# Smaller conv weight slabs, a moved down projection, and the final gain on ScalarE

## The edit

The 1536 KB slab of the three conv projections becomes three slabs of 512 KB, each freed after its projection. In the FFN, the down projection of the group before the last comes behind all units of the last group. In the final norm ScalarE multiplies the gain into `RH` after the square, and the product with the reciprocal root is a plain tensor-tensor product, 6 of 16 of them on GpSimd.

```diff
--- before.py
+++ after.py
@@ -505,7 +505,8 @@
     for j in range(4):
         ring.add(w_r[j], KC, 256)
     for j in range(8):
-        ring.add(w_conv[j], 3, KC, 128)
+        for u in range(3):
+            ring.add(w_conv[j][:, u * KC * 128:(u + 1) * KC * 128], KC, 128)
     for j in range(8):
         ring.add(w_out[j], KC, 256)
     for j in range(2):
@@ -530,18 +531,22 @@
                 ring.add(w_xo[h - 1, n], 4, 1024)
     for n in range(2):
         ring.add(w_xo[3, n], 4, 1024)
-    di = 0
+    fd_at = [0]
+    for f0, f1 in FG:
+        fd_at.append(fd_at[-1] + (f1 - f0) // 2)
+
+    def add_down(gi):
+        ng = FG[gi][1] - FG[gi][0]
+        for n in range(fd_at[gi], fd_at[gi + 1]):
+            ring.add(w_fd[n], ng, 4096 // ng)
+
     for gi, (f0, f1) in enumerate(FG):
-        ng = f1 - f0
-        if gi == 0:
-            ring.add(w_fgu[f0], 2, KC, 128)
-        for c in range(f0 + 1, f1):
+        for c in range(f0 + (gi > 0), f1 + (gi + 1 < len(FG))):
             ring.add(w_fgu[c], 2, KC, 128)
-        if gi + 1 < len(FG):
-            ring.add(w_fgu[f1], 2, KC, 128)
-        for q in range(ng // 2):
-            ring.add(w_fd[di], ng, 4096 // ng)
-            di += 1
+        if gi + 2 < len(FG):
+            add_down(gi)
+    add_down(len(FG) - 2)
+    add_down(len(FG) - 1)
     ring.limit = 3
     ring.pump()
     with nc.allow_non_contiguous_dma(reason="small constant loads"):
@@ -938,19 +943,20 @@
                         TS(RB[:, 8 + jj, :], t_[:, :], glan[:, jj:jj + 1], MUL)
                     yield
         for jj in range(8):
-            i, w = ring.get()
             for u in range(3):
+                i, w = ring.get()
                 for ci, (a, b) in enumerate(C3):
                     bank = pa[:, ci, 0:b - a]
-                    S.mms([(bank, w[:, u, k, :], RA[:, k, a:b], k == 0, k == KC - 1) for k in range(KC)])
+                    S.mms([(bank, w[:, k, :], RA[:, k, a:b], k == 0, k == KC - 1) for k in range(KC)])
                     if u == 0:
                         TT(t1[:, a:b], bank, rstd2[:, a:b], MUL)
                     elif u == 1:
                         TT(t3b[:, a:b], bank, rstd[:, a:b], MUL)
                     else:
                         TT(t1[:, a:b], bank, t1[:, a:b], MUL)
+                    if ci == 2:
+                        ring.free(i)
                     if u == 2 and ci == 2:
-                        ring.free(i)
                         tails(utl[:, jj, :], t1)
                         A_(t2[:, :], t1[:, :], AF.Copy, scale=convw[:, 2, jj:jj + 1])
                         taps(t2, t1, convw, jj, pcc[:, jj, :].rearrange("p (s r) -> p s r", s=16))
@@ -1342,7 +1348,9 @@
             fgu(fc)
         if gi + 1 < len(FG):
             fgu(f1)
+        if gi + 2 < len(FG):
             down(gi)
+    down(len(FG) - 2)
     S.store('sp', o_ffn.rearrange("p (j r) -> p j r", j=FC), gtl[:, :, :])
 
     f0, f1 = FG[-1]
@@ -1362,7 +1370,7 @@
 
         def ys(d4):
             for dm in range(4 * d4, 4 * d4 + 4):
-                STT(RH[:, dm, a:b], RH[:, dm, a:b], gains[:, 4, dm:dm + 1], rl[:, a:b], MUL, MUL)
+                TT(RH[:, dm, a:b], RH[:, dm, a:b], rl[:, a:b], MUL, eng='pool' if dm in (2, 5, 8, 10, 13, 15) else 'dve')
             S.store('sp', y_r[:, 4 * d4:4 * d4 + 4, a:b], RH[:, 4 * d4:4 * d4 + 4, a:b])
         return ys
 
@@ -1385,6 +1393,7 @@
             else:
                 A_(s_[:, 0:n], RH[:, dm, a:b], AF.Square)
                 TT(acc[:, a:b], acc[:, a:b], s_[:, 0:n], ADD, eng='pool')
+            A_(RH[:, dm, a:b], RH[:, dm, a:b], AF.Copy, scale=gains[:, GI['fin'], dm:dm + 1])
             if dm == 6 and pend is not None:
                 ys = fin(*pend)
             if dm in (7, 9, 11, 13) and ys is not None:
```

## What the kernel has to compute

```python
def mixer(...):
    proj = xn @ w_in                       # bg, cg, vc: three conv projections of width 1024
    yc, conv_new = causal_conv(cg * vc, conv_prev, conv_w)
    conv_out = bg * yc
    ...                                    # GLA heads with a recurrent state
    out = jnp.concatenate([conv_out, o], axis=-1) @ w_out

def conv_ffn(hn, prev, w_g, w_u, c_w, c_b, w_d):
    gc, new_prev = causal_conv(hn @ w_g, prev, c_w)
    return (jax.nn.silu(gc + c_b) * (hn @ w_u)) @ w_d, new_prev

y = rmsnorm(h, norm_final)                 # h * rsqrt(mean(h*h) + EPS) * gain
```

## The kernel as it stood

| what | value |
|---|---|
| median of 3 runs | 2225.39 us (2221.05 to 2344.08) |
| profiled execution | 2222.16 us |
| span of the slowest core | 2221.1 us |
| spans of the 8 cores | 2202.6 to 2221.1 us |
| PE (TensorE) busy | 2015.6 us, 91% |
| DVE (VectorE) busy | 954.2 us, 43% |
| ACT (ScalarE) busy | 473.3 us, 21% |
| POOL (GpSimd) busy | 293.6 us, 13% |
| chain that ended last, by engine | PE 82%; DMA 9%; DVE 4%; ACT 3% |

### Its profile

One profiled execution on the slowest core, in us unless ns is written; L12 is line 12 of the kernel. 1 busy time (PEld: TensorE's weight loads), 2 busy tenths in 40 slices (PEclk: granted clock), 3 DMA queues, 4 the chain that ended last, 5 costly groups with the idle time before them and its releaser, 6 DMA issues.

```text
span 2221.1 us, 33502 instructions; the slowest of 8 cores (2202.6 to 2221.1 us)
## 1 busy us (share of the span) xinstructions
PE 2015.6 (91%) x13822; PEld 1294.0 (58%) x13822; DVE 954.2 (43%) x1446; ACT 473.3 (21%) x753; POOL 293.6 (13%) x280
## 2 busy tenths in 40 slices
PE   3768998879999999799977999999999999999995
PEld 1547777545665665355544666666666666666653
DVE  4543311335663332155656454433434334433447
ACT  4544211211331221111134201101101101100132
POOL 1000000001111000000014212102201201111243
PEclk9879999989999999899989999999999999999997
DMA  9334875766246745979883343344334433443324
GB/s 242 82 100 72 162 126 108 167 163 168 60 77 140 169 74 101 165 140 159 158 163 58 58 76 68 66 76 77 69 65 76 76 71 64 76 76 69 66 51 162
DMA packets 45334, 233.22 MB, mean 105 GB/s; under 512 B 4816, under 2 KB 11520, under 8 KB 25344
## 3 DMA queue, kind: packets, MB, share of 16 engines
q0 software_dynamic: 24144, 170.37, 43.4%
q1 hardware_dynamic: 21040, 60.71, 8.3%
HBM read 378.47 MB, written 22.96 MB: 181 GB/s over the span
## 4 chain that ended last, share of the span: by engine, by line
PE 82%; DMA 9%; DVE 4%; ACT 3%; issue 2%; POOL 0%; SPq 0%; DVEq 0%; ACTq 0%; POOLq 0%
PE pa L154 47%; PE pb L154 30%; PE pc L154 3%; PE pd L154 2%; DMA s_ws<-w_xv 2%; DMA s_stg<-x_all 2%; DMA s_ws<-w_xq 2%; DVE s_RH L406 1%; DVE s_RH L394 1%; DMA s_ws<-w_conv 1%; DMA s_ws<-w_xo 1%; DMA o_mv<-s_ostg 1%; DMA s_stgp<-x_pre 1%; DMA s_ws<-w_v 0%; ACT s_scr L387 0%
## 5 line engine op out<-in xcount | busy, mean ns | idle before, releaser
L154 PE MATMUL pa<-s_RA,s_ws 128*128 128x364 bf16 x4464 | 723.2, 319 | 31.0 <-DMA s_ws<-w_conv 14.2
L154 PEld LDWEIGHTS pa<-s_RA,s_ws 128*128 128x128 bf16 x4464 | 431.7, 97 | 291.9 <-issue 44.2
L154 PE MATMUL pb<-s_RA,s_ws 128*128 128x364 bf16 x2384 | 390.6, 320 | 8.1 <-DVE s_gs L402 4.6
L154 PE MATMUL pa<-s_RB,s_ws 128*128 128x364 bf16 (+2 forms) x2112 | 349.7, 322 | 24.6 <-DVE s_RH L394 17.0
L154 PEld LDWEIGHTS pb<-s_RA,s_ws 128*128 128x128 bf16 x2384 | 232.7, 98 | 150.7 <-issue 16.1
L154 PEld LDWEIGHTS pa<-s_RB,s_ws 128*128 128x128 bf16 x2112 | 206.7, 98 | 155.4 <-issue 38.1
L154 PE MATMUL pb<-s_RB,s_ws 128*128 128x364 bf16 (+2 forms) x1536 | 252.8, 319 | 6.0 <-DVE s_RH L394 2.2
L394 DVE TENSOR_TENSOR s_RH<-pa,s_RH 128x364 f32<-128x364 f32 (+3 forms) x224 | 161.9, 725 | 137.2 <-PE pa L154 127.6
L154 PEld LDWEIGHTS pb<-s_RB,s_ws 128*128 128x128 bf16 x1536 | 149.4, 97 | 97.1 <-issue 9.3
L394 DVE TENSOR_TENSOR s_gs<-pb,s_rstdf 128x1092 f32<-128x1092 f32 x43 | 55.7, 1296 | 261.8 <-PE pb L154 261.8
L406 DVE SCALAR_TENSOR_TENSOR s_cc<-s_gs,s_cf,s_cc 128x1027 f32<-128x1027 f32 (+3 forms) x176 | 125.1, 771 | 68.5 <-ACT s_cc L387 68.5
(11 more groups left out here) (364 smaller groups left out, 1626.3 us busy)
## 6 DMA issues: line engine op xcount, KB each, us to landing
s_ws<-w_fgu POOLq DMA_DIRECT2D x44, 1024.0 KB, 9.0
s_ws<-w_fd POOLq DMA_DIRECT2D x22, 1024.0 KB, 9.0
s_ws<-cache_mem_k POOLq DMA_DIRECT2D x16, 1024.0 KB, 13.2
s_ws<-cache_mem_v POOLq DMA_DIRECT2D x16, 1024.0 KB, 11.3
s_ws<-w_conv POOLq DMA_DIRECT2D x8, 1536.0 KB, 12.1
s_stg<-x_all SPq DMA_DIRECT2D x8, 1092.0 KB, 17.8
s_RH<-x_all SPq DMA_DIRECT2D x16, 546.0 KB, 26.4
s_ws<-w_xk POOLq DMA_DIRECT2D x8, 1024.0 KB, 10.9
```

The source lines that it names most:

```text
L154: last = pe.matmul(o, lhsT=l, rhs=r, start=st, stop=sp, skip_group_check=True)
```

## Expected

The prediction took TensorE to bound the kernel, its matmuls being 82% of the chain that ended last. Gains of 16 + 5 + 11 = 32 to 33 us from some 2223 us gave 2190 us, between 2174 and 2206 us.

## Measured

New time over old: 0.9919, so faster.

The changed kernel takes 2205.19 us (median of 5 runs, 2203.87 to 2521.22) against 2223.09 us for the kernel before on the same chip: a ratio of 0.9919, 95% interval 0.9902 to 0.9937. The time lies in the range that was given (2174 to 2206 us), at its edge: 18 us were gained where 33 were forecast, and only the width of the range, 16 us to either side, takes that in.

A forecast was written before the change was run, and what follows sets the result against it.

The forecast's parts named there:

- The final norm: Last chunk: gains on ScalarE and 6 of 16 products on GpSimd take over a third off VectorE; 11 us gained.
- The conv weights: Conv slabs of one unit fit into gaps, load a slab earlier, TensorE's stop goes: 16 us gained.
- The strongest way to a slower kernel: Small conv loads queue behind other transfers, each of three parts waited for: 40 us for 13.5 us, about 2234 us.
- The down projection: Last FFN group: the 4.29 us wait for GpSimd's product goes, and about 1 us of slow matmuls; 5 us gained.

## Review

### Why the forecast was half right

Main cause. The gain of 18 us comes from two stops of TensorE that are gone: 14.1 us where it had waited for the first conv weights, and 5.2 us at the last down projection (means over 8 cores). With the conv slabs alone the kernel took 2209.0 us, where the kernel before took 2221.57 us in the same series; with the norm put back as it was, the changed kernel kept its gain (2205.74 us, a ratio of 0.9926 to the kernel before, against 0.9919 for the whole change). The final norm, from which 11 us were forecast, brought nothing: its stretch, from the first summing of squares on TensorE to the end, went from 62.2 to 63.3 us.

- The conv weights, forecast at 16 us (13.5 us of waiting and 2.5 us at the lower clock): right in mechanism, 14.1 us measured. A slab of one unit goes out when any slab ahead of it is freed, the first at 435.2 us and not at 471.7 us, which is two slabs of the r projection earlier and not one (they are freed 17 us apart), and on none of the 8 cores does anything wait for one. The wait had been 11.3 to 14.5 us depending on the core, 12.85 us in the mean, so the core that was read was one of the longer ones.
- The strongest way to a slower kernel, small loads that are each waited for, did not come: no wait at all, with a median landing of 6.3 us.
- The down projection, forecast at 5 us: right, 5.2 us. Between the kernel with the conv slabs alone and the one with the conv slabs and the moved down projection, its stretch differs by 4.5 us. A wait of 1.76 us for an eviction, which the forecast did not have, came in place of the 4.29 us for GpSimd, and the slow first matmuls went.
- The final norm is the step that failed: the forecast was that VectorE loses over a third of its work to GpSimd, whose products take 0.83 us beside it, as though the two engines ran independently. They do not. In the last chunk ten products on VectorE beside six on GpSimd took 7.81 us; with all sixteen on VectorE they took 6.32 us. TensorE's wait for the last sums, forecast to fall from 10.23 to some 4 us, rose to 11.80 us. Run freely side by side the two shares would have taken 6 x 0.83 = 4.98 us, strictly one after the other 10 x 0.395 + 4.98 = 8.93 us: the measured time lies nearer to the second.
- It was so before the change as well, with GpSimd's sums of squares. In the kernel with all products on VectorE, four products of 392 columns took 3.26 us beside two sums and 1.99 us when the sums were left out; the whole stretch fell from 64.9 to 52.0 us then. The page before held the hint: the products took 3.41 us for four of 392 columns beside GpSimd, 0.85 us each, but 7.29 us for sixteen of 308 columns with GpSimd idle, 0.456 us each; in proportion to the columns that would be 0.58 us.
- Not every VectorE instruction is held up. In the changed kernel's timeline the residual adds, with one operand in PSUM, are not slowed beside GpSimd:

```profile
2157.53 2.00 POOL L394 TENSOR_TENSOR s_RH<-s_RH,s_rstdf 128x392 f32<-128x392 f32 x2
2157.75 0.46 DVE L394 TENSOR_TENSOR s_RH<-pb,s_RH 128x308 f32<-128x308 f32 x1
2158.10 0.62 ACT L387 ACTIVATE s_RH<-s_RH,s_cf 128x392 f32<-128x392 f32 x1
2158.13 0.46 DVE L394 TENSOR_TENSOR s_RH<-pa,s_RH 128x308 f32<-128x308 f32 x1
```

The adds take 0.46 us each under GpSimd's products, the time that they take alone (0.47 us with GpSimd idle). They differ from the products in the operation as well as in the place of an operand, and no run parts the two. The Trainium skill, "SBUF — State Buffer", section "Who interferes with whom", names the place: a VectorE instruction with two SBUF inputs contends with a GpSimd instruction that reads SBUF, and one with at most one SBUF input, outside VectorE's two-port modes, doesn't. The trace agrees on both. The Trainium skill, on the same page, section "SBUF: two separate sides", also calls the shared ports an exclusive lock, held for the whole instruction; by that the two would go strictly one after the other, 8.93 us at the end, and the measured 7.81 us show some overlap.

- The gain pass on ScalarE was taken as free, and was not: it stands in ScalarE's order ahead of the reciprocal root, which came 2.7 us after the sums instead of 0.1 us. With the pass left out the stretch took 60.8 us, 2.5 us less.
- GpSimd's order was overlooked in the same way: two of its products, 1.98 us, stand ahead of the last two sums of squares, for which TensorE waits. From the last residual add to the end of the last sum the changed kernel takes 4.24 us, the kernel before 2.05 us, and the changed kernel with all products on VectorE 2.25 us. So part of the longer wait is order and not contention.

The norm's stretch adds up step by step: 62.2 us as before; 64.9 us with plain products all on VectorE and the gain pass; 60.9 us with six of sixteen given to GpSimd in the first two chunks' norms, where VectorE also has the residual adds to do; 63.3 us with six given away in the last chunk's as well, where it has nothing else (1.5 of these last 2.4 us are the products, the rest lies where the last store lands). What the sharing won inside the chunks, the gain pass and the end took back. That left 18 us of the 33.

How the overlap of the two engines comes about, somewhere between sharing and taking turns, was not separated, nor how much of the 64.9 - 52.0 = 12.9 us without the sums is the missing chain behind the last square. The plain products and the gain pass always came together in the runs with all products on VectorE, so the 2.7 us between 62.2 and 64.9 us belongs to both.

### What to carry to other kernels

Handing elementwise work with two SBUF operands from VectorE to GpSimd frees little where the two would overlap: price the pair near the sum of both, not the larger of both (here 7.81 us, where the sum is 8.93 us and the larger 4.98 us), and let GpSimd's work fall beside VectorE instructions that read PSUM. In a ring buffer, a slab that needs several adjoining units may have to wait for the slab ahead of it though as many units are free in pieces; cut it to the size at which it is consumed. Work put on an idle engine is not free where a step of the critical chain stands behind it in that engine's order: a gain pass ahead of a root cost 2.5 us here, two products ahead of the last sums held these back by 2 us.

### What the runs showed of the hardware that was not expected

- VectorE's product of two SBUF operands, 392 columns in float32, four in a row: 1.99 us with GpSimd idle, 3.26 us beside two GpSimd sums of 308 columns, which take 1.22 and 1.15 us there instead of 0.83 us. Both sides are slowed.
- The plain product is shorter than the form with a scalar per partition: sixteen of 308 columns in 6.32 against 7.29 us, both with GpSimd idle.
